# Half of each key page's transfer issued by ScalarE instead of SyncE, in a hybrid decoder layer in float32

## The chip, the cores and the metric

The kernel runs on one core of one Trainium2 chip. The metric is the device time of one execution in microseconds (us). Of the kernel before there are three runs, with a median of 1896.72 us (1895.01 to 1905.65).

## What is computed

One layer of a decoder with two kinds of tokens: 272 of a prompt (16 learned meta tokens and 256 others) and 32 samples (8 sequences of 4 new tokens, each with 2048 tokens of cached keys and values, in 16 pages of 128 tokens). All is float32. Cut to what matters here:

```python
z = rms_norm(x) @ w_in                    # q | k | v | conv pair, 5120 columns
k_past = cache_k[page_table]              # 8 sequences x 16 pages x 128 tokens x 1024
v_past = cache_v[page_table]
o = diff_attn(q, [k_past, k], [v_past, v])  # two softmaxes per head, subtracted
c = conformer_conv(u)                     # 31 taps, layer norm, silu
x = x + [rms_norm(o), c] @ w_out
x = x + relu(rms_norm(x) @ w_up)**2 @ w_down
```

The weights are read in 368 chunks of 512 KB. The cached keys and values are 128 pages of 512 KB each, 16 a sequence.

## The kernel before

Each engine has its own stream of instructions, written by hand and executed in that order; semaphores tie them together. SyncE (SP in the profile, SPq for its queue) issues loads of weights and keys, GpSimd (POOL) the loads of cached values.

**Weights.** A visit `n` multiplies all tokens by 512 columns of a weight matrix. Its 16 row tiles come as 8 chunks of 512 KB through four `raw` buffers. Of each chunk ScalarE (ACT) makes the rounded half `w_hi` (`hi(n, j)`, line 925), VectorE (DVE) the rest `w_lo` (`lo(n, j)`, line 1252), and TensorE (PE) does three products per tile with them (`products`, lines 547 to 549). There are only two buffers of `w_hi` and `w_lo`.

**Keys.** `load_keys(s, j)` on SP reads the page's number from SBUF (line 316), waits until its buffer is free and issues four DMAs of 128 KB, one per quarter of the page's columns (line 322). There are 8 page buffers. DVE transposes each page (line 1388); after four pages, a group, PE computes their scores (`score`, line 626), and ACT copies them out (`group`, line 985), which lets DVE take the group's maximum. A score also sets free the four buffers for the pages two groups on. After the fourth group come the maximum over all, five exponentials on ACT (line 1014), and in the next body their transposition (`turn_probs`), the copies `pT` and the products with the values (line 674).

**Bodies.** The work is paired by `body(ks, vs, n)`, of 16 steps `j`: keys of sequence `ks`, values of sequence `vs` (the one before), and visit `n`. In the order of the engines:

- bodies 0 to 4 (keys of sequences 0 to 4) run with visits 5 to 9 of `w_in`; body 0 has no values. At step j = 4, 8, 12 PE does a score, then the products of two row tiles with the chunk it already has, and at step j + 2 it needs the chunk that ACT casts right after `group` and DVE finishes in `lo`. DVE does its `lo` of that step ahead of its next transposes.
- bodies 5 and 6 run with the prompt's attention and the convolution: ACT has `stage_q`, `p_exp`, `p_copy`, `sub_square` and `sub_root`, DVE the 31 taps (line 1363), `p_max` (line 1479) and `p_diff`.
- body 7 runs with the convolution's layer norm; the last body has only values. Then follow the output projection and the MLP, from about 930 us to the end, in which no key is loaded.

Bodies 1 and 2, 3 and 4, and 5 and 6 are iterations of loops (`Fori`) on ACT.

Of the kernel before, what the change touches and what calls it, by code (L numbers as in the profile page):

```python
# [11 lines left out]
ds = bass.ds  # L12
# [7 lines left out]
N_SEQ = 8  # L20
# [6 lines left out]
KT = D // P  # L27
# [7 lines left out]
N_PAGES = 16  # L35
# [10 lines left out]
QD = 32  # L46
NB = P // QD
# [3 lines left out]
SG = 4  # L51
KS = 2 * SG
NG = N_PAGES // SG
# [32 lines left out]
def build_step(nc, x_prompt, x_sample, cache_k, cache_v, state_conv, page_table, meta_tokens,  # L86
# [4 lines left out]
    with ctx:  # L91
        def sb(name, shape, dt=F32):
            return ctx.enter_context(nc.sbuf_tensor(name, shape, dt))
# [10 lines left out]
        def sem(name):  # L104
            return ctx.enter_context(nc.semaphore(name))
# [13 lines left out]
        pages_sb = sb("pages_sb", [1, N_SEQ * N_PAGES], I32)  # L119
# [71 lines left out]
        pages_in = sem("pages_in")  # L191
        raw_in = [sem(f"raw_in{r}") for r in range(RAW)]
        k_in = [sem(f"k_in{r}") for r in range(KS)]
# [7 lines left out]
        x_turned = sem("x_turned")  # L201
        a_hi_ok = sem("a_hi_ok")
        a_lo_ok = sem("a_lo_ok")
        set_t = sem("set_t")
# [85 lines left out]
        k_pages = kin.rearrange("n p h d -> n p (h d)")  # L290
        v_pages = kout.rearrange("n p h d -> n p (h d)")
        st = state_conv[0]
        n_phys = k_pages.shape[0]
# [3 lines left out]
        def w_chunk(w, row, col):  # L297

            return w[ds(row, CK * P), ds(col, VC)].rearrange("(k p) n -> p k n", p=P)

        block = ctx.enter_context(nc.Block())


        @block.sync
        def _(sp):
# [8 lines left out]
            def load_keys(s, j, used=True):  # L314

                r = sp.value_load(pages_sb[0:1, ds(N_PAGES * s + j, 1)], min_val=0, max_val=n_phys - 1)  # L316
                slot = j % KS
                rows = k_pages[ds(r, 1)].rearrange("a (r g) (b e) -> (a r) g b e", g=NB, b=NB)
                if used:
                    sp.wait_ge(sc_mm, NG * s + j // SG - 1)  # L320
                for b in range(NB):
                    sp.dma_start(k_page[QD * b:QD * (b + 1), slot].rearrange("p g q c -> p g (q c)"), rows[:, :, b, :])\  # L322
                      .then_inc(k_in[slot], 16)


            xp = x_prompt[0]
# [21 lines left out]
            def body(ks, n=None, nxt=None, first=False):  # L348

                for j in range(N_PAGES):  # L350
                    load_keys(ks, j, not first or j >= KS)
                    if n is not None and j % 2 == 1:
                        c = (j - 1) // 2 + RAW
                        if c < NC:
                            load_w(n, c, w_src(n, c))
                        else:
                            load_w(n + 1, c - NC, nxt(n + 1, c - NC))
# [33 lines left out]
            for g in range(4):  # L391
                cols = slice(VC * g, VC * (g + 1))
                for i in range(3):
                    b = 3 * g + i
# [523 lines left out]
        def _(act):  # L918
            fn = nc.scalar.activation

            def hi(n, j):

                act.wait_ge(raw_in[j % RAW], 16 * (NC // RAW * n + j // RAW + 1))
                free(act, n, j)
                nc.scalar.copy(w_hi[:, j % SPL], raw[:, j % RAW]).then_inc(hi_ok, 1)  # L925
# [48 lines left out]
            act.wait_ge(lam_v, 2)  # L974
            fn(lam_exp[:], lam_sum[:], ACT.Exp).then_inc(lam_a, 1)

            def body(ks, vs, n, beside=None, after=None):


                def group(g):  # L980

                    act.wait_ge(sc_mm, NG * ks + g + 1)
                    if vs is not None:
                        act.wait_ge(pt_mm, NG * vs + g + 1)
                    nc.scalar.copy(s_rows[:, SG * P * g:SG * P * (g + 1)].rearrange("p (j c g) -> p j c g", j=SG, g=NB),  # L985
                                   aux[:, g % 2, :].rearrange("p (j g c) -> p j c g", j=SG, g=NB)).then_inc(s_ev, 1)

                for j in range(N_PAGES):
                    if vs is not None and j in (0, 2):
                        act.wait_ge(pt_mm, NG * vs + j + 1)  # L990
                        nc.scalar.copy(pT[:, :, SG * j:SG * (j + 1)].rearrange("p b j (s t) -> p (j s) b t", t=DEC),
                                       aux[:, 2, :].rearrange("p (k b t) -> p k b t", b=2 * NB, t=DEC)[:, :, 0:NB])\
                            .then_inc(pt_a, 1)
                    if ks is not None and j % SG == 0 and j:
                        group(j // SG - 1)
                    if n is not None and j % 2 == 0 and j:
                        if j < 14:
                            hi(n, j // 2 + 1)
                        else:
                            hi(n + 1, 0)  # L1000
                    if beside:
                        beside(j)
                if beside:
                    beside(N_PAGES)
                if n is not None:
                    hi(n + 1, 1)
                if ks is not None:
                    group(NG - 1)
                    act.wait_ge(nm_ok, ks + 1)
                    for g in range(NG + 1):  # L1010
                        keys = s_rows[:, SG * P * g:SG * P * (g + 1)] if g < NG else s_rows[:, PAST:PAST + N_SMP]
                        act.wait_ge(s_ev, 2 + NG * (ks + 1))
                        act.wait_ge(sn_a, ks + 1)
                        fn(keys, keys, ACT.Exp, bias=neg_max[:, 0:1], accum_out=s_sum[:, g:g + 1]).then_inc(exp_ok, 1)
                if after:
                    after()

            body(0, None, ATT_FIRST)
            with act.Fori(0, Z_VISITS - ATT_FIRST - 1) as s:
                body(s + 1, s, s + ATT_FIRST + 1)  # L1020
            with act.Fori(Z_VISITS - ATT_FIRST - 1, PAIR_V) as s:
                n = s + ATT_FIRST + 1
                body(s + 1, s, n)
                for m in range(MT):
                    act.wait_ge(acc_free, MT + MT * n + m + 1)
                    fn(tmp[:, m, :], tmp[:, m, :], ACT.Exp, scale=-1.0).then_inc(gate_e, 1)

            b = 0
            for base, row, parts in ((16, 0, NAT), (8, 0, NAT), (24, 32, ((T_P - 32, 32), (T_P, N_SMP)))):
                for i, (_, n) in enumerate(parts):  # L1030
                    buf, slot = (v_nat, (i + 1) % 4) if base == 16 else (k_nat, i if base == 8 else i + 2)
# [87 lines left out]
                            act.wait_ge(ln_s, 3 * (c - 3))  # L1119
                        fn(tmp[:, c % 4, 0:T_OUT], z[:, 16 + c, 0:T_OUT], ACT.Exp, scale=-1.0).then_inc(ln_e, 1)  # L1120

            body(N_SEQ - 1, N_SEQ - 2, None, layer_norm)

            def round_conv(j):

# [104 lines left out]
            for b in range(0, 12, 2):  # L1230
                g, i = b // 3, b % 3
                n = P if i < 2 else N_SMP
# [6 lines left out]
        def _(dve):  # L1239
# [53 lines left out]
            for t, (_, n) in enumerate(TOK):  # L1293
                v.tensor_scalar(rb[0:n, t, :], ones[0:n, :], inv[0:n, t:t + 1], None, ALU.mult).then_inc(set_v, 1)
# [440 lines left out]
```

## Time and profile before

| | |
|---|---|
| runs | 1896.72 us median of 3 |
| profiled execution | 1907.8 us, its span 1906.1 us |
| PE, DVE, ACT busy | 83%, 54%, 33% of the span |
| DMA, keys | 512 issues of 128 KB on SP |
| DMA, values | 128 issues of 512 KB on POOL |
| stage with keys | about 181 to 923 us of the span |
| PE clock, mean | 0.90 of full |

The span is from the first to the last instruction of one profiled execution. A row of the timeline gives the start, the duration, the engine and line, what was written and read, the count of instructions merged into it, and in brackets how long the engine had been idle and who released it.

### The profile page before, as it was taken

Reading aid. Unit: us, or ns where it says so; the run is one execution under the profiler, and the core shown is the slowest. Engines: PE = TensorE matmul, PEld = TensorE weight load, DVE = VectorE, ACT = ScalarE, POOL = GpSimd, SP = SyncE. Lnnn points to the kernel's source line nnn. Section 1 sums busy time; section 2 is a strip of 40 time slices with the busy share of each in tenths; the row PEclk is TensorE's granted clock in tenths of the full one; section 3 lists DMA queues with packets and bytes.
Section 4 is the critical chain, followed back from the end, with each engine's and each line's share of the span. In section 5 each row is a group of like instructions: output and inputs, shape, how many; then the busy total and the mean of one; then the engine's idle time right before and its main releaser. Section 6 shows DMA issues by size and latency. Waiting matters only on the chain.

```text
span 1906.1 us, 33966 instructions
## 1 busy us (share of the span) xinstructions
PE 1577.2 (83%) x11299; PEld 1381.4 (72%) x11299; DVE 1037.8 (54%) x1504; ACT 619.9 (33%) x956; POOL 143.5 (8%) x265
## 2 busy tenths in 40 slices
PE   6998776667666644654599999999999999999998
PEld 4998553444444322332279999999999999999998
DVE  3567553444456996977343555444544454445544
ACT  4333121111214222332133544333433343334432
POOL 3000000011012442001100000000000000000000
PEclk9999887888887666767589999999999999999999
DMA  6544679999999453658534555555554555555554
GB/s 183 185 135 144 199 223 259 236 245 254 258 239 241 121 156 89 188 155 242 193 113 153 156 157 165 165 165 165 166 164 165 166 165 164 166 165 165 165 165 136
DMA packets 196609, 340.08 MB, mean 178 GB/s; under 512 B 17531, under 2 KB 83123, under 8 KB 195936
## 3 DMA queue, kind: packets, MB, share of 16 engines
q1 hardware_dynamic: 175888, 267.31, 50.2%
q0 software_dynamic: 20640, 71.86, 12.4%
q8 instruction: 30, 0.49, 0.1%
q14 instruction: 51, 0.42, 0.1%
HBM read 334.00 MB, written 5.96 MB: 178 GB/s over the span
## 4 chain that ended last, share of the span: by engine, by line
PE 60%; SPq 11%; DVE 10%; issue 8%; DMA 8%; ACT 1%; DVEq 1%; POOL 0%; ACTq 0%; POOLq 0%
PE acc L547 18%; PE acc L549 18%; PE acc L548 18%; SPq L322 9%; DMA k_page<-in_cache_k 7%; DVE z L1363 3%; SPq L316 2%; DVE k_page L1388 2%; PE aux L626 1%; DVE tmp L1567 1%; SPq L309 1%; DMA v_page<-in_cache_v 1%; PE acc L565 1%; DVE w_lo L1252 1%; DVE tmp L1502 1%
## 5 line engine op out<-in xcount | busy, mean ns | idle before, releaser
L1252 DVE TENSOR_TENSOR w_lo<-raw,w_hi 128x1024 fp32r<-128x1024 f32 x368 | 449.9, 1223 | 527.6 <-ACT w_hi L925 525.8
L925 ACT CAST w_hi<-raw 128x1024 fp32r<-128x1024 f32 x368 | 385.8, 1049 | 729.9 <-PE acc L549 729.9
L547 PE MATMUL acc<-a_hi,w_hi 128*128 128x288 f32 (+1 forms) x1920 | 590.0, 307 | 31.7 <-DVE w_lo L1252 24.2
L548 PE MATMUL acc<-a_lo,w_hi 128*128 128x288 f32 (+1 forms) x1920 | 578.5, 301 | 0.0
L549 PE MATMUL acc<-a_hi,w_lo 128*128 128x288 f32 (+1 forms) x1920 | 578.3, 301 | 0.0
L547 PEld LDWEIGHTS acc<-a_hi,w_hi 128*128 128x128 f32 x1920 | 368.3, 192 | 73.4 <-issue 36.0
L548 PEld LDWEIGHTS acc<-a_lo,w_hi 128*128 128x128 f32 x1920 | 368.7, 192 | 0.5
L549 PEld LDWEIGHTS acc<-a_hi,w_lo 128*128 128x128 f32 x1920 | 368.8, 192 | 0.0
L549 PE MATMUL acc<-h_hi,w_lo 128*128 128x288 f32 x1024 | 302.2, 295 | 0.0
L548 PE MATMUL acc<-h_lo,w_hi 128*128 128x288 f32 x1024 | 301.5, 294 | 0.0
L547 PE MATMUL acc<-h_hi,w_hi 128*128 128x288 f32 x1024 | 301.1, 294 | 0.0
L1388 DVE STREAM_TRANSPOSE k_page<-k_page 128x1024 f32<-128x1024 f32 x128 | 157.3, 1235 | 177.2 <-DMA k_page<-in_cache_k 177.0
L626 PE MATMUL aux<-k_page,q_cur 128*32 128x512 f32 x512 | 92.8, 862 | 146.4 <-DVE k_page L1388 146.3
L549 PEld LDWEIGHTS acc<-h_hi,w_lo 128*128 128x128 f32 x1024 | 192.1, 188 | 0.0
L547 PEld LDWEIGHTS acc<-h_hi,w_hi 128*128 128x128 f32 x1024 | 192.1, 188 | 0.0
L548 PEld LDWEIGHTS acc<-h_lo,w_hi 128*128 128x128 f32 x1024 | 192.1, 188 | 0.0
L626 PEld LDWEIGHTS aux<-k_page,q_cur 128*32 128x32 f32 x512 | 17.0, 137 | 192.4 <-issue 139.8
L470 POOL DMA_DIRECT2D v_page<-in_cache_v x128 | 68.5, 535 | 791.4 <-PE aux L674 728.9
L1363 DVE SCALAR_TENSOR_TENSOR z<-z,taps x240 | 120.2, 565 | 0.0
L985 ACT COPY s_rows<-aux 128x512 f32<-128x512 f32 x32 | 18.8, 587 | 263.6 <-PE aux L626 263.6
L674 PE MATMUL aux<-v_page,pT 128*16 128x256 f32 x1024 | 92.1, 450 | 10.9 <-DMA v_page<-in_cache_v 10.9
L756 PE MATMUL acc<-ident,prob 128*128 128x128 f32 (+1 forms) x40 | 11.6, 408 | 65.3 <-DVE prob L1491 65.3
(210 smaller groups left out, 1026.8 us busy)
## 6 DMA issues: line engine op xcount, KB each, us to landing
v_page<-in_cache_v POOLq DMA_DIRECT2D x128, 512.0 KB, 7.9
k_page<-in_cache_k SPq DMA_DIRECT2D x512, 128.0 KB, 5.6
raw<-in_w_up SPq DMA_DIRECT2D x128, 512.0 KB, 3.6
raw<-in_w_down SPq DMA_DIRECT2D x128, 512.0 KB, 3.7
raw<-in_w_in SPq DMA_DIRECT2D x80, 512.0 KB, 4.4
raw<-in_w_out SPq DMA_DIRECT2D x32, 512.0 KB, 3.7
x_nat<-in_x_prompt SPq DMA_DIRECT2D x3, 1024.0 KB, 7.9
out<-y_nat SPq DMA_DIRECT2D x8, 256.0 KB, 2.9
```

The costliest lines, as they stand in the source:

```text
L316: r = sp.value_load(pages_sb[0:1, ds(N_PAGES * s + j, 1)], min_val=0, max_val=n_phys - 1)
L322: sp.dma_start(k_page[QD * b:QD * (b + 1), slot].rearrange("p g q c -> p g (q c)"), rows[:, :, b, :])\
L470: pool.dma_start(v_page[:, slot], v_pages[ds(r, 1)].rearrange("a p n -> p (a n)")).then_inc(v_in[slot], 16)
L547: mm(out, wh, ah, start=(kt == 0), stop=False)
L548: mm(out, wh, al, start=False, stop=False)
L549: last = mm(out, wl, ah, start=False, stop=(kt == KT - 1))
L626: last = mm(aux[QD * c:QD * (c + 1), g % 2, :].rearrange("p (k c) -> p k c", c=QD), q_cur[:, 2 * c + half, :], keys[:, :, 2 * c + half, :] ...
L674: last = mm(aux[QD * b:QD * b + HR, 3, 0:2 * P].rearrange("p (a c) -> p a c", a=2), pT[:, b, j, :], v_page[:, j % VR, 2 * P * b:2 * P * (b ...
L925: nc.scalar.copy(w_hi[:, j % SPL], raw[:, j % RAW]).then_inc(hi_ok, 1)
L1252: v.tensor_tensor(w_lo[:, j % SPL], raw[:, j % RAW], w_hi[:, j % SPL].bitcast(F32), ALU.subtract)\
L1363: v.scalar_tensor_tensor(dst, src, w, dst, ALU.mult, ALU.add).then_inc(cv_p, 1)
L1388: v.transpose(keys, keys).then_inc(kt_ok, 1)
```

## The change

SP issues only quarters 0 and 1 of each key page. Quarters 2 and 3 of the first 8 pages are issued by ACT ahead of body 0, after it has computed `lam_exp`; those of the later pages are issued by ACT in `group`, right after it has issued the copy of a group's scores: after groups 0 and 1 the pages 8 to 11 and 12 to 15 of the same sequence, after groups 2 and 3 the pages 0 to 3 and 4 to 7 of the next. ACT reads the page number itself. It needs no new wait, since `group` has already waited for the score that frees the four buffers. Values stay on POOL, and the DMAs are the same in number, size and completion count.

```diff
@@ SP
+        def key_rows(r, b):
+            return k_pages[ds(r, 1)].rearrange("a (r g) (b e) -> (a r) g b e", g=NB, b=NB)[:, :, b, :]
+        def key_quarter(slot, b):
+            return k_page[QD * b:QD * (b + 1), slot].rearrange("p g q c -> p g (q c)")
...
-                for b in range(NB):
-                    sp.dma_start(k_page[QD * b:QD * (b + 1), slot].rearrange("p g q c -> p g (q c)"), rows[:, :, b, :])\
-                      .then_inc(k_in[slot], 16)
+                for b in range(NB // 2):
+                    sp.dma_start(key_quarter(slot, b), key_rows(r, b)).then_inc(k_in[slot], 16)
@@ ACT
+            def load_keys(s, j):
+                r = act.value_load(pages_sb[0:1, ds(N_PAGES * s + j, 1)], min_val=0, max_val=n_phys - 1)
+                for b in range(NB // 2, NB):
+                    act.dma_start(key_quarter(j % KS, b), key_rows(r, b)).then_inc(k_in[j % KS], 16)
+            act.wait_ge(x_turned, KT)
+            act.wait_ge(set_t, 6)
+            act.wait_ge(pages_in, 16)
+            for j in range(KS):
+                load_keys(0, j)
@@ ACT, group(g), behind the copy of scores
+                    if g < NG // 2:
+                        for j in range(SG):
+                            load_keys(ks, KS + SG * g + j)
+                    elif more:
+                        for j in range(SG):
+                            load_keys(ks + 1, SG * g - KS + j)
```

On ACT, in the loop that holds bodies 1 and 2, the copy of a group's scores stood directly ahead of the next cast of weights. Before (a row is a line and an operation; ISA and REGISTER_ALU are waits and sums in registers):

```order
L991 COPY pT<-aux 128x16x4x4
L923 ISA
L914 ISA
L925 CAST w_hi<-raw 128x1024
L982 ISA
L985 COPY s_rows<-aux 128x512
L914 REGISTER_ALU
L925 CAST w_hi<-raw 128x1024
```

At the same place of the changed kernel (its lines are other ones: 985 is now the DMA, 1001 the copy, 929 the cast), the first of the four pages:

```order
L929 CAST w_hi<-raw 128x1024
L998 ISA
L1001 COPY s_rows<-aux 128x512
L983 ISA
L983 TENSOR_LOAD pages_sb
L983 ISA x2
L985 ISA
L985 DMA k_page<-in_cache_k 32x4x256
L985 ISA
L985 DMA k_page<-in_cache_k 32x4x256
```

The seven rows from `L983 ISA` on stand there four times, and only then comes the cast that followed the copy before. The same stands behind the fourth group's copy, ahead of the exponentials.

On SP, in the loop over the same bodies, one load of weights and the page behind it. Before:

```order
L309 DMA raw<-in_w_in 128x2x512
L316 ISA
L316 TENSOR_LOAD pages_sb
L316 ISA x2
L322 ISA
L322 DMA k_page<-in_cache_k 32x4x256
L322 ISA
L322 DMA k_page<-in_cache_k 32x4x256
L322 ISA
L322 DMA k_page<-in_cache_k 32x4x256
L322 ISA
L322 DMA k_page<-in_cache_k 32x4x256
```

And now, up to the next page's number (315 is the load of weights, 322 the page's number, 327 the DMA of keys):

```order
L315 DMA raw<-in_w_in 128x2x512
L322 ISA
L322 TENSOR_LOAD pages_sb
L322 ISA x2
L327 ISA
L327 DMA k_page<-in_cache_k 32x4x256
L327 ISA
L327 DMA k_page<-in_cache_k 32x4x256
L322 ISA
L322 TENSOR_LOAD pages_sb
```

Two DMAs per page are gone from SP; the reading of the page's number stays on SP and stands on ACT too. From the branch into it to the branch back, the loop of bodies 1 and 2 has 40 rows on ACT before and 151 now, that of bodies 5 and 6 has 134 and 245, and SP's loop of bodies 1 to 3 has 206 and 142.

## Rows read from the trace of the kernel before

**Rows 1.** The page's fourth part: the chain that ended last, shares of the span.

```profile
PE 60%; SPq 11%; DVE 10%; issue 8%; DMA 8%; ACT 1%; DVEq 1%; POOL 0%; ACTq 0%; POOLq 0%
```

**Rows 2.** Windows: stretch, its us, busy us by engine, PE clock, DMA share, GB/s.

```profile
206.00:253.00 47.00, 31.84 (x192) 22.51 (x191) 22.16 (x20) 8.69 (x10) 0.00 (x0) 0.83 0.66 196
...
333.00:421.00 88.00, 56.22 (x409) 37.41 (x405) 35.88 (x49) 14.27 (x25) 8.45 (x16) 0.83 1.04 238
```

**Rows 3.** Timeline of ACT: copies of the groups' scores.

```profile
205.90 0.59 ACT L985 COPY s_rows<-aux 128x512 f32<-128x512 f32 x1 [4.46 <-PE aux L626]
...
253.00 0.59 ACT L985 COPY s_rows<-aux 128x512 f32<-128x512 f32 x1 [8.91 <-PE aux L626]
...
588.88 0.59 ACT L985 COPY s_rows<-aux 128x512 f32<-128x512 f32 x1 [10.51 <-PE aux L626]
```

**Rows 4.** Timeline of SP: eight DMAs of keys, two pages, merged in a row.

```profile
360.48 10.70 SPq L322 DMA_DIRECT2D k_page<-in_cache_k  x8
...
375.06 6.50 SPq L322 DMA_DIRECT2D k_page<-in_cache_k  x8
```

**Rows 5.** Chain by time, 360 to 460 us: start, us, what.

```profile
385.97 0.56 SPq L322
...
387.39 0.56 SPq L322
```

**Rows 6.** Line 309 alone: SP's loads of weights, ns min/median/max.

```profile
L309 SPq DMA_DIRECT2D raw<-in_w_up x128: 372/373/373, 1064.5 to 1777.5; - x128
```

**Rows 7.** Timeline of ACT ahead of body 0.

```profile
188.33 0.20 ACT L975 ACTIVATE lam_exp<-lam_sum 1x2 f32<-1x2 f32 x1 [1.70 <-DVE lam_sum L1326]
```

**Rows 8.** Timeline of ACT, DVE and PE: a cast, a `lo`, a transpose, a score.

```profile
206.38 1.05 ACT L925 CAST w_hi<-raw 128x1024 fp32r<-128x1024 f32 x1
...
380.96 1.22 DVE L1252 TENSOR_TENSOR w_lo<-raw,w_hi 128x1024 fp32r<-128x1024 f32 x1 [0.27 <-ACT w_hi L925]
382.11 1.24 DVE L1388 STREAM_TRANSPOSE k_page<-k_page 128x1024 f32<-128x1024 f32 x1
...
249.29 3.64 PE L626 MATMUL aux<-k_page,q_cur 128*32 128x512 f32 x16 [6.34 <-DVE k_page L1388]
```

**Rows 9.** Timeline of ACT, PE and DVE where body 2 follows body 1.

```profile
332.68 0.59 ACT L985 COPY s_rows<-aux 128x512 f32<-128x512 f32 x1 [9.55 <-PE aux L626]
334.44 0.72 ACT L1014 ACTIVATE s_rows<-s_rows,neg_max 128x512 f32<-128x512 f32 x1 [1.18 <-DVE neg_max L1422]
...
339.05 0.31 PE L651 MATMUL aux<-pick_s,s_rows 128*32 128x32 f32 x2
...
348.97 0.39 DVE L1391 COPY pT<-aux 128x256 f32<-128x256 f32 x1
```

**Rows 10.** Timeline of ACT, PE and DVE in bodies 5 and 6.

```profile
662.98 0.59 ACT L985 COPY s_rows<-aux 128x512 f32<-128x512 f32 x1 [2.50 <-PE aux L626]
...
665.35 0.71 PE L744 MATMUL acc<-z,tmp 128*128 x4 [1.14 <-ACT tmp L1044]
...
675.94 0.48 DVE L1479 TENSOR_REDUCE pstat<-acc 128x1 f32<-128x144 f32 x2
```

**Rows 11.** Timeline of ACT and DVE in body 7.

```profile
864.13 0.59 ACT L985 COPY s_rows<-aux 128x512 f32<-128x512 f32 x1 [8.61 <-PE aux L626]
865.83 3.24 ACT L1111 ACTIVATE tmp<-z 128x288 f32<-128x288 f32 x8 [1.11 <-DVE z L1549]
873.80 0.59 ACT L985 COPY s_rows<-aux 128x512 f32<-128x512 f32 x1 [4.72 <-PE aux L626]
874.28 0.51 ACT L928 ACTIVATE rstd<-acc,eps 128x288 f32<-128x288 f32 x1
...
878.58 1.91 DVE L1553 RECIPROCAL rstd<-rstd 128x288 f32<-128x288 f32 x1
...
890.56 1.25 DVE L1388 STREAM_TRANSPOSE k_page<-k_page 128x1024 f32<-128x1024 f32 x1 [2.12 <-DMA k_page<-in_cache_k]
```

**Rows 12.** Chain by time, 400 to 414 us: SP's loop turns back.

```profile
404.74 7.91 issue
```

More of the change, by code:

```diff
@@ L317, in load_keys @@
                 slot = j % KS
-                rows = k_pages[ds(r, 1)].rearrange("a (r g) (b e) -> (a r) g b e", g=NB, b=NB)
                 if used:
                     sp.wait_ge(sc_mm, NG * s + j // SG - 1)
-                for b in range(NB):
-                    sp.dma_start(k_page[QD * b:QD * (b + 1), slot].rearrange("p g q c -> p g (q c)"), rows[:, :, b, :])\
-                      .then_inc(k_in[slot], 16)
+                for b in range(NB // 2):
+                    sp.dma_start(key_quarter(slot, b), key_rows(r, b)).then_inc(k_in[slot], 16)
             xp = x_prompt[0]
@@ L975, in _, with body @@
             fn(lam_exp[:], lam_sum[:], ACT.Exp).then_inc(lam_a, 1)
-            def body(ks, vs, n, beside=None, after=None):
+            def load_keys(s, j):
[7 more added lines that the diff above has]
+                load_keys(0, j)
+            def body(ks, vs, n, beside=None, after=None, more=True):
                 def group(g):
@@ L1120, in layer_norm @@
                         fn(tmp[:, c % 4, 0:T_OUT], z[:, 16 + c, 0:T_OUT], ACT.Exp, scale=-1.0).then_inc(ln_e, 1)
-            body(N_SEQ - 1, N_SEQ - 2, None, layer_norm)
+            body(N_SEQ - 1, N_SEQ - 2, None, layer_norm, more=False)
             def round_conv(j):
```

## The prediction

> **What bounds the kernel now.** I looked first at where keys are loaded (about 181 to 923 us), since the change touches nothing behind it. The chain that ended last [rows 1] gives SP's queue 11% of the span: SP is on the path by issuing, not by moving bytes. The stage isn't of one kind, and the windows tell the parts apart [rows 2]. In body 0, which loads no values, the 16 DMA engines are busy 0.66 at 196 GB/s, and PE, the busiest engine, is busy 31.8 of 47 us: its pace is SP's. In body 2 the DMA share is 1.04 at 238 GB/s and PE is busy 56 of 88 us: DMA is full. The copies of scores [rows 3] give the lengths: from group 0 of body 0 (205.9) to its last group (253.0) 47.1 us, so 15.7 per group, and to the last group of body 4 (588.9) 335.9 us, so 84.0 per body.
>
> Then what SP pays. Two DMAs of one page start 0.75 us apart: of two pages in 6.50 us [rows 4], 0.56 is the last issue and 1.42 the step to the next page with its number [rows 5], and the other six steps share 4.52. Four quarters cost 3*0.75 + 1.42 = 3.7 us a page.
>
> **What the change removes.** SP saves two steps a page, 1.5 us, 24 us a body. In body 0 this could pay. In bodies 1 to 4 it could only bring what DMA leaves, and bytes and packets stay the same.
>
> **What it adds.** On ACT a page costs 0.75 + 1.42 = 2.17 us if ACT issues as SP does, and the four pages behind a score X = 8.7 us. No row shows a DMA issued by ACT. From below, with the issue of weights, 0.37 for 0.56 us [rows 6], a step is 0.19 shorter and X = 7.2; from above, two pages of SP took 10.70 instead of 6.50 us when DMA was behind [rows 4], and with half of such a delay in every group X would be about 10.8. I take 8.7, since the DMAs are the very ones that SP issued. ACT is 33% busy, but its queue is in order: what stands behind the copy waits for X.
>
> **Mid-body groups, bodies 0 to 4.** Behind the copy C stands the cast of the chunk that PE needs two steps later. It starts at C + 8.8 instead of C + 0.5 and ends at C + 9.9 (1.05 [rows 8]); DVE's `lo` ends at C + 11.2 (1.22). DVE does it ahead of the next pages' transposes, so behind it come two transposes, the next `lo` and a last transpose, 3*1.24 + 1.22 = 4.9 us. PE needs as long (two tiles of products and of values). Then the score of 3.64 us and 0.1 to its copy: C + 19.9. Group to group takes 19.9 us, by ACT, DVE and PE and not by keys.
>
> - Body 0: three groups, 59.7 instead of 47.1: +13.
> - Its start: ACT is free at 188.5 [rows 7] and issues eight pages until 205.8. The cast follows, and DVE's `lo` ends at 208.2, ahead of the fourth transpose (209.4) and the score (213.1). The first copy stood at 205.9: +7.
> - Bodies 1 to 4, from a last group to the next body's first: five exponentials stand behind X. The first starts at C + 8.8 instead of C + 1.8 (334.44 - 332.68 [rows 9]), 7.1 us late. PE needs what all five give for its products of the new keys; they stood at C + 6.4 (339.05), and 7.1 us late is C + 13.5. From there to the last work ahead of the next score it took 8.9 to 9.9 us (until 348.97, when DVE starts the last `pT`). With the score that makes 26 us. The body is 26 + 3*19.9 = 86 us against 84.0: +2 each, +8 in all. So the wait for full DMA is replaced by one for ACT: DMA then has slack, which is why I don't add both.
>
> **Bodies 5 to 7.** Behind the last group of body 4 the exponentials and the gates' exponentials come 7 us late: +7. Behind those of bodies 5 and 6 stand the same, then `sub_root` and the next body's `pT`: +7 each, +14. In their three other groups the copies of probabilities, `stage_q`, PE's scores and DVE's `p_max` follow the copy. PE's started 2.4 us behind the copy (665.35 - 662.98 [rows 10]), of which 0.7 is waiting, so C + 10.5 now, and DVE's maxima need its end, about C + 12.5. They stood 13.0 behind the copy (675.94), with DVE on taps in between. This group costs nothing, and others, whose maxima stood nearer (9 to 11 us), cost 1 to 3: +8 over six. In body 7 [rows 11] ACT's squares start at C + 8.8 instead of C + 1.7 (865.83 - 864.13), and the root at C + 8.8 instead of C + 0.5 (874.28 - 873.80): 15.4 us in all. Of this DVE takes in 3.8 us, by which the root was ready (874.8) ahead of its use at 878.58, and 2.1 us of a wait for keys at 890.56: +10. The body issues no keys in its last two groups.
>
> **Sum.** 7 + 13 + 8 + 7 + 14 + 8 + 10 = +67 us: the profiled execution of 1907.8 would be 1975. It lay 11 us above the median of the runs, so against this 1896.7 + 67 = 1964 us.
>
> **A rule weighed.** The windows show DMA at 1.04 with the keys issued by one engine and values by another [rows 2], so a further issuer has nothing to fill in bodies 1 to 4. The Trainium skill (DMA: Bandwidth & Descriptors, "Issuing engines are not separate DMA queues") says that DMAs from several engines run on the same 16 DMA engines and interleave, and that only the sequencer's time is saved. By that rule as by the row, bodies 1 to 4 can't win more than their gaps, and body 0 could.
>
> **Rivals.**
>
> - *ACT pays more* (chance 0.22). DMAs back up, as for SP at 360 us [rows 4], or ACT's loops stall when they turn back. SP's loop of 206 rows cost 7.9 us there [rows 12]; ACT's grow from 40 to 151 and from 134 to 245 rows. Three turns of 7.9 us are 24 us, and X of 10.8 in the 16 groups of bodies 1 to 4 is 34: 1990 to 2022, and up to 2040 with both in full. Against it: SP's 142 rows may fit, and ACT has half as many DMAs underway. The Trainium skill (Runtime: NRT & Kernel Launch, "Instruction fetch mechanics") says that a taken branch whose target isn't among the two pages of 16 KiB held forces a fetch before anything goes on. No row here shows the pages; it speaks for this rival.
> - *Faster* (0.08): SP's issuing was the bound and ACT's hides. This needs a cheap issue on ACT. Each microsecond of X is worth 2 (start) + 3 + 16 + 1 + 2 + 6 + 2 = 32 us of the sum, so it decides at X = 8.7 - 67/32 = 6.6, about 0.5 us a step. With X near 3, body 0 would go at the 13 us of its fastest group (-8), its start gain 3, and bodies 1 to 4 would all run at the 79.7 us of body 1, the shortest (253.0 to 332.68 [rows 3, 9]; -17): 1869. For it speaks SP's 11% [rows 1]; against it that one SP step costs 0.75 and even the weights' issue 0.37 [rows 6].
> - *No change* (0.05): X is about 6.6, or PE's and DVE's waits take in more of it: 1890 to 1906.
> - *My forecast* (0.65): 1920 to 1995.
>
> **How the numbers follow.** The forecast's own range comes from X of 7.2 (-48: 1916) and the loop turns (+24: 1988). The range for all takes in most of the dearer rival: 1918 to 2040. About 0.5% (9.5 us) is what a measurement of this kernel can tell from no change. Slower is 0.65 + 0.22, the same 0.05, faster 0.08.
>
> **What the profile would show.** Right: in bodies 0 to 4 the cast behind a score's copy starts some 9 us after the copy; groups of body 0 stand about 20 us apart; the DMA share of bodies 1 to 4 stays below 1.04; the first exponential stands 9 us behind the last copy; ACT's eight DMAs take 8.7 us with four page numbers; SP waits for scores instead of issuing. Wrong: if the cast comes within 6 us, or if the groups of body 0 are nearer than 15.7 us; if bodies 1 to 4 are far longer than 86 us, then something else than X holds ACT, or keys land later.

## The result and the profile after

The changed kernel takes 1995.3 us (median of 4 runs, 1987.7 to 1999.3) against 1901.2 (4 runs on the same chip, 1895.0 to 1906.0): a ratio of 1.049 (95%: 1.044 to 1.054), 94 us slower. The profiled execution has a span of 1997.6 us, 91.5 more than before.

The page's fourth part, shares of the chain that ended last (before: [rows 1]):

```profile
PE 65%; ACTq 10%; DVE 8%; issue 6%; DMA 5%; ACT 3%; SPq 1%; DVEq 1%; POOL 0%; POOLq 0%
```

SP's queue fell from 11% to 1% and ACT's rose from 0% to 10%. That a queue stands here says that work is issued there on the path. It doesn't yet say whether the issue is too slow or stands in the way of something.

The third and sixth part of the page: the two queues of SP and ACT (packets, MB, share of 16 engines), and their key issues (KB each, us to landing):

```profile
q1 hardware_dynamic: 139024, 233.74, 40.3%
...
q10 hardware_dynamic: 36864, 33.57, 7.5%
...
k_page<-in_cache_k SPq DMA_DIRECT2D x256, 128.0 KB, 6.1
k_page<-in_cache_k ACTq DMA_DIRECT2D x256, 128.0 KB, 7.2
```

ACT's DMAs have a hardware queue of their own (q10). Windows of body 0 (213 to 269) and body 2 (362 to 449), columns as in [rows 2]:

```profile
213.00:269.00 56.00, 34.41 (x196) 28.45 (x192) 21.86 (x20) 8.96 (x11) 0.00 (x0) 0.77 0.55 165
362.00:449.00 87.00, 57.44 (x409) 40.48 (x403) 35.52 (x49) 13.94 (x24) 8.44 (x16) 0.82 1.00 232
```

DMA moves less per us than before, in body 0 above all (165 instead of 196 GB/s, at a share of 0.55 instead of 0.66). There it is not what became the bound. In body 2 (232 instead of 238 GB/s, at a share of 1.00) this view alone leaves it open.

Timeline of ACT around the first score's copy, and where body 1 follows body 0:

```profile
190.43 15.69 ACTq L985 DMA_DIRECT2D k_page<-in_cache_k  x16
206.22 1.04 ACT L929 CAST w_hi<-raw 128x1024 fp32r<-128x1024 f32 x1 [16.61 <-issue]
213.44 0.59 ACT L1001 COPY s_rows<-aux 128x512 f32<-128x512 f32 x1 [6.18 <-PE aux L630]
214.14 7.77 ACTq L985 DMA_DIRECT2D k_page<-in_cache_k  x8
222.01 1.99 ACT L929 CAST w_hi<-raw 128x1024 fp32r<-128x1024 f32 x2 [7.99 <-issue]
...
268.82 0.58 ACT L1001 COPY s_rows<-aux 128x512 f32<-128x512 f32 x1 [0.78 <-PE aux L630]
269.51 7.73 ACTq L985 DMA_DIRECT2D k_page<-in_cache_k  x8
277.37 0.72 ACT L1036 ACTIVATE s_rows<-s_rows,neg_max 128x512 f32<-128x512 f32 x1 [7.97 <-issue]
```

The cast stands 8.57 us behind the copy (222.01 - 213.44), in [rows 3, 8] 0.48. X, the time for which the four pages hold ACT, was forecast at 8.7. The exponentials start 8.55 us behind their copy, in [rows 9] 1.76.

The copies of scores give the stages. Each number below is the difference of two starts in the timeline of ACT; "4 to 5" goes from body 4's last copy to body 5's first, "body 5" from its first to its last.

| us | before | after | more | forecast |
|---|---|---|---|---|
| to the first copy | 205.9 | 213.4 | 7.5 | 7 |
| body 0 | 47.1 | 55.4 | 8.3 | 13 |
| bodies 1 to 4 | 335.9 | 356.1 | 20.3 | 8 |
| 4 to 5 | 45.7 | 52.4 | 6.6 | 7 |
| body 5 | 94.0 | 108.8 | 14.7 | 8 for both |
| body 6 | 76.2 | 89.7 | 13.4 | |
| 5 to 6, 6 to 7 | 36.5, 22.8 | 39.9, 29.7 | 3.4, 6.9 | 14 for both |
| body 7 | 58.1 | 68.6 | 10.4 | 10 |
| the rest | 983.8 | 983.7 | -0.1 | 0 |

A trace is one execution. The runs of one kernel lay up to 31 us apart (of the kernel with one page a step, below: 1848.5 to 1879.5 us), so a difference of some 10 us in a long stage, read from one trace of each kernel, is weak by itself.

### The profile page after: what moved, and what is told of

It reads as the page before. It is cut to its first block, busy times and chain, and to the rows that moved or that the text cites. A ratio compares the mean times of both kernels' runs of the same rounds, so it can differ in the third digit from the quotient of the medians.

```text
span 1997.6 us, 34444 instructions
## 1 busy us (share of the span) xinstructions
PE 1597.4 (80%) x11299; PEld 1409.8 (71%) x11299; DVE 1040.0 (52%) x1504; ACT 621.3 (31%) x957; POOL 143.0 (7%) x265
## 4 chain that ended last, share of the span: by engine, by line
PE 65%; ACTq 10%; DVE 8%; issue 6%; DMA 5%; ACT 3%; SPq 1%; DVEq 1%; POOL 0%; POOLq 0%
PE acc L551 19%; PE acc L553 18%; PE acc L552 18%; ACTq L985 7%; DMA k_page<-in_cache_k 4%; PE aux L630 3%; ACTq L983 3%; DVE k_page L1410 2%; DVE z L1385 2%; DVE w_lo L1274 1%; ACT w_hi L929 1%; ACT s_rows L1036 1%; DVE tmp L1589 1%; PE aux L678 1%; DMA v_page<-in_cache_v 1%
## 5 line engine op out<-in xcount | busy, mean ns | idle before, releaser
L551 PE MATMUL acc<-a_hi,w_hi 128*128 128x288 f32 (+1 forms) x1920 | 600.1, 313 | 107.3 <-DVE w_lo L1274 99.8
L552 PE MATMUL acc<-a_lo,w_hi 128*128 128x288 f32 (+1 forms) x1920 | 586.6, 306 | 0.0
L553 PE MATMUL acc<-a_hi,w_lo 128*128 128x288 f32 (+1 forms) x1920 | 585.5, 305 | 0.0
L551 PEld LDWEIGHTS acc<-a_hi,w_hi 128*128 128x128 f32 x1920 | 376.1, 196 | 147.2 <-DVE w_lo L1274 104.0
L552 PEld LDWEIGHTS acc<-a_lo,w_hi 128*128 128x128 f32 x1920 | 377.1, 196 | 0.5
L553 PEld LDWEIGHTS acc<-a_hi,w_lo 128*128 128x128 f32 x1920 | 376.5, 196 | 0.0
L630 PE MATMUL aux<-k_page,q_cur 128*32 128x512 f32 x512 | 77.1, 730 | 80.5 <-DVE k_page L1410 80.5
L748 PE MATMUL acc<-z,tmp 128*128 x128 | 35.9, 422 | 62.7 <-ACT tmp L1066 62.7
L748 PEld LDWEIGHTS acc<-z,tmp 128*128 128x128 f32 x128 | 30.2, 319 | 74.1 <-issue 74.1
## 6 DMA issues: line engine op xcount, KB each, us to landing
v_page<-in_cache_v POOLq DMA_DIRECT2D x128, 512.0 KB, 7.0
raw<-in_w_up SPq DMA_DIRECT2D x128, 512.0 KB, 3.5
raw<-in_w_down SPq DMA_DIRECT2D x128, 512.0 KB, 3.7
raw<-in_w_in SPq DMA_DIRECT2D x80, 512.0 KB, 3.8
raw<-in_w_out SPq DMA_DIRECT2D x32, 512.0 KB, 3.7
```

Source lines behind the costliest of these rows:

```text
L551: mm(out, wh, ah, start=(kt == 0), stop=False)
L552: mm(out, wh, al, start=False, stop=False)
L553: last = mm(out, wl, ah, start=False, stop=(kt == KT - 1))
L630: last = mm(aux[QD * c:QD * (c + 1), g % 2, :].rearrange("p (k c) -> p k c", c=QD), q_cur[:, 2 * c + half, :], keys[:, :, 2 * c + half, :] ...
L748: mm(acc[:, i, k0:k1], q_st[:, i, P * blk:P * (blk + 1)], z[:, ds(8 + h, 1), PAD + k0:PAD + k1].rearrange("p a t -> p (a t)"), start=True, ...
```

## The experiments

Two theories stood after the result. **A:** ACT's queue is in order, and the work behind the four pages waits for them. **B:** the keys themselves come late, since a page is complete only with its last quarter and two issuers now have to come to it. Diffs are against the changed kernel where nothing else is said. The three runs that follow, and the one that moves only the last group's pages, share the same runs of before (median 1902.8 us).

**ACT reads, SP issues.** SP issues all quarters again, and ACT only reads page numbers in the place of its DMAs.

```diff
-                for b in range(NB // 2):                       # SP
+                for b in range(NB):
...
                 r = act.value_load(...)                        # ACT
-                for b in range(NB // 2, NB):
-                    act.dma_start(...)
+                for _ in range(3):
+                    act.value_load(...)
```

> SP issues all four quarters again, as before the change. At every place where the change made ScalarE issue the DMAs of four pages, ScalarE only reads page numbers, three per page and 12 per group (24 ahead of body 0), and does nothing with them. At about 0.7 us a read this holds its queue for some 8.4 us a group, nearly what the DMAs did (8.6). Theory A (the loss is the time that ScalarE's queue is held ahead of the cast, the exponentials and the attention's copies, whatever holds it): 1.04 to 1.055 of before. Theory B (the loss comes from keys split over two rings, so that a page is whole later): as before, 0.995 to 1.005, since all keys come from SP again.

1.027 (1.021 to 1.032), 1954.1 us. Timeline of ACT at the first group:

```profile
208.06 0.58 ACT L1000 COPY s_rows<-aux 128x512 f32<-128x512 f32 x1 [4.46 <-PE aux L630]
214.78 1.99 ACT L929 CAST w_hi<-raw 128x1024 fp32r<-128x1024 f32 x2 [6.14 <-issue]
```

The time lies between what the two theories gave (1.04 to 1.055, and 0.995 to 1.005), since a read was cheaper than expected: ACT was held for 6.7 us instead of 8.6, with no DMA of its own, and the kernel lost 51 us. Against the changed kernel 1.85 us less of X are 43 us less of loss, 23 us for each (the prediction's sum has 32). So a held queue is enough for a loss of this kind: every quarter came from SP here, and B isn't needed for it.

**One page a step.** ACT issues one page in each of the steps j, behind the cast, instead of four behind each copy; ahead of body 0 it issues four.

```diff
-            for j in range(KS):
+            for j in range(SG):
                 load_keys(0, j)
...  in group(g), behind the copy
-                    if g < NG // 2:
-                        for j in range(SG):
-                            load_keys(ks, KS + SG * g + j)
-                    elif more: ...
...  at the end of each step j
+                    if ks is not None and j < N_PAGES - SG:
+                        load_keys(ks, SG + j)
+                    elif ks is not None and more:
+                        load_keys(ks + 1, SG + j - N_PAGES)
```

> The same DMAs on ScalarE and SP as in the change, but ScalarE issues one page's two quarters at the end of each of a body's 16 steps, behind its cast or attention work of that step, instead of four pages right behind a score's copy. Ahead of body 0 it issues four pages, not eight. Nothing stands between the copy and the cast or between the copy and the exponentials. Theory A: 2.2 us a step fit beside PE's work of a step, and the loss is gone: 0.985 to 1.01 of before. Theory B: keys are split as in the change, 1.03 to 1.05. If long loops on ScalarE are what costs, this kernel has them too and stays over 1.01.

0.977 (0.969 to 0.986), 1860.7 us: the same DMAs from the same two engines, faster than before. Timeline of ACT in body 1:

```profile
300.00 0.59 ACT L1001 COPY s_rows<-aux 128x512 f32<-128x512 f32 x1 [5.41 <-PE aux L630]
300.48 1.05 ACT L929 CAST w_hi<-raw 128x1024 fp32r<-128x1024 f32 x1
300.88 3.46 ACTq L985 DMA_DIRECT2D k_page<-in_cache_k  x4
304.55 1.04 ACT L929 CAST w_hi<-raw 128x1024 fp32r<-128x1024 f32 x1 [3.01 <-PE acc L553]
```

The cast follows its copy directly, and the next had to wait for PE anyway (3.01 us). The copies give 38.0 us for body 0 (47.1 before) and 293.4 for bodies 1 to 4 (335.9); each later stage is within 2.2 us of before. B is out: split pages came early enough for a kernel that is faster than theory A had expected (0.985 to 1.01). That the gain lies in bodies 1 to 4 contradicts my reading that DMA was full there, which is taken up below.

**One quarter on ACT**, three on SP (`range(NB - 1)` and `range(NB - 1, NB)`), in the places of the change:

> SP issues quarters 0 to 2, ScalarE only quarter 3, at the places of the change: four pages hold ScalarE for 4 x 1.4 = 5.7 us instead of 8.6. Theory A: body 0's groups about 17 us apart (19 to 20 in the forecast, 15.7 before), first exponential 4 us late instead of 7, bodies 1 to 4 back at DMA's pace: 1.008 to 1.022 of before, less than two thirds of the loss. Theory B: half as much of each page on the second ring, half the loss or more, 1.025 to 1.045.

1.007 (1.004 to 1.011), 1913.5 us, just under what A gave. X is 5.5 us here (copy 205.59, cast 211.05). With X of 8.6, 6.7 (no DMA) and 5.5 the loss is 94, 51 and 11 us: it grows with the time held. The price of a microsecond can't be read from the three alone, though, since the one with reads has all its keys on one queue and the others have them on two: of the 40 us between 6.7 and 5.5, 16 are in bodies 1 to 4 (337.5 and 321.8 us), where the second queue gains by itself, as shown below.

**Behind the exponentials.** Only the last group's four pages move, to the end of the body.

```diff
                     nc.scalar.copy(s_rows[...], aux[...]).then_inc(s_ev, 1)
+                    if g < NG - 1:
+                        ahead(g)
...  behind the exponentials and after()
+                if ks is not None:
+                    ahead(NG - 1)
```

> As the change, but what ScalarE issues for the fourth group of a body stands behind the five exponentials and the work that closes the body, not ahead of them. Theory A: ends of bodies 4, 5 and 6 give back about 7, 3 and 7 us, and of the 7 us at each of bodies 0 to 3 about half is given back (the next body's first pT copy now waits): 1.03 to 1.04 of before. Theory B: unchanged at about 1.049.

1.036 (1.031 to 1.041), 1967.8 us. Stages: 6 to 7 came back to 23.0, 5 to 6 to 37.5, bodies 1 to 4 to 324.0 from 356.1; body 0 (54.9), body 5 (108.7) and body 6 (89.6) stayed. From 4 to 5 nothing came back (51.6), since the four pages still stood ahead of the gates' exponentials. So the waits behind the last group could be taken away by themselves, and those behind the others stayed.

**Four pages, behind the work.** The same burst of four pages, but behind the cast and, in bodies 5 to 7, behind the attention's work of the step; the last group's at the end of the body. Eight pages ahead of body 0, as in the change.

```diff
                     if beside:
                         beside(j)
+                    if ks is not None and j % SG == 0 and j:
+                        ahead(j // SG - 1)
...
+                if ks is not None:
+                    ahead(NG - 1)
```

> The change with one reordering: ScalarE still issues four pages at once, but at the end of the step in which the scores were copied (behind the cast or the attention's copies), and behind the exponentials for the fourth group. The queue is held as long as in the change, 8.6 us a group. Theory A in its sharper form (not the held time costs, but what is queued behind it): in bodies 0 to 4 the cast that follows is needed only some 10 us later, in bodies 5 and 6 the next exponentials 13 us behind the copy, so nearly nothing is lost: body 0 at 38 to 42 us, bodies 1 to 4 below before, bodies 5 and 6 within 3 us of before, the gates' exponentials behind body 4 some 5 us late, 0.98 to 0.995. If the held time itself costs wherever it stands: 1.02 or more.

0.994 (0.991 to 0.998), 1894.5 us, with 10 runs against 23 of before (1903.2). Timeline of ACT in body 1:

```profile
279.26 0.59 ACT L1001 COPY s_rows<-aux 128x512 f32<-128x512 f32 x1 [4.63 <-PE aux L630]
279.74 1.05 ACT L929 CAST w_hi<-raw 128x1024 fp32r<-128x1024 f32 x1
280.13 7.69 ACTq L985 DMA_DIRECT2D k_page<-in_cache_k  x8
```

ACT issues the same eight DMAs in the same time (7.69 us), and the loss of 94 us is gone, by their place alone. This is the sharpest form of A: what stands behind the four pages sets most of the price. It isn't free, though. In this trace bodies 1 to 4 took 294.6 us, 41 less than before, as with one page a step, and this gain covers what the held queue still costs: the first copy stands at 212.6 (6.7 late), body 0 took 46.6 (38 to 42 were expected), 4 to 5 lost 4.9 and body 7 3.7, while bodies 5 and 6 lost only 1.3 and 0.4. With one page a step the same DMAs gave 1860.7 us, 34 less.

It follows too that the 94 us are what is left of two effects. Against one page a step the change lost 135 us (1995.3 and 1860.7), 63 of them in bodies 1 to 4.

**The change in bodies 5 to 7 only**, one page a step in bodies 0 to 4. In bodies 5 to 7 the four pages stand behind a group's copy; those of the last group go one by one in the first steps of the next, so that body ends are free.

```diff
                         group(j // SG - 1)
+                        if beside:
+                            for i in range(SG):
+                                page(j + i)
...
+                    if ks is not None and (j < SG or not beside):
+                        page(j)
```

> One page a step in bodies 0 to 4; in bodies 5 to 7 the DMAs of groups 0 to 2 stand right behind the copies of scores as in the change, those of group 3 are spread over the next body's first four steps. It prices the six groups in the middle of bodies 5 and 6, for which the forecast had 8 us. If this term alone was too small and its size is local, body 5 and body 6 (from the first to the last copy) are 12 to 16 us longer each than before, and body 7 about 10, with the steps between bodies as before: 35 to 40 us over the kernel with one page a step, about 0.995 to 1.0 of before. If the 28 us came from keys late out of bodies 1 to 4, bodies 5 and 6 lose under 5 us each.

1.001 (0.998 to 1.003), 1905.7 us. Body 5 took 109.4 (+15.4), body 6 90.2 (+13.9), body 7 68.9 (+10.8); 4 to 5, 5 to 6 and 6 to 7 stood within 0.7 us of before. So what bodies 5 and 6 lost in the change is local to their groups and wasn't handed on by a late start.

**Where the gain of spread pages is from.** Two theories: **I**, SP has fewer issues and its time was the bound; **II**, keys, and with them weights, get through sooner with a second queue. The four runs that follow share their runs of before (median 1899.9 us). First before with SP's page number computed instead of read, so that its page step is shorter; this loads other pages' keys than the reference's, so the samples' outputs differ.

```diff
-                r = sp.value_load(pages_sb[0:1, ds(N_PAGES * s + j, 1)], min_val=0, max_val=n_phys - 1)
+                r = N_PAGES * s + j
```

> The kernel before, but SP computes the number of a key page (16 times the sequence plus the page) instead of reading it from the table, so the keys are those of other pages. All quarters stay on SP and on one ring; a page costs SP about 3.0 us instead of 3.7. Theory I (SP's issuing time is what bodies 0 to 4 wait for, even where the DMA share reads 1.04): body 0 about 40 instead of 47 us, bodies 1 to 4 about 78 instead of 84 on average, 0.98 to 0.99 of before. Theory II (one page a step gained because two rings move keys faster than one): bodies 1 to 4 stay at 82 to 86 us, at most body 0 gains, 0.995 to 1.0.

0.988 (0.984 to 0.993), 1881.0 us. Body 0 fell to 39.0, nearly all that it gained with spread pages (38.0), but bodies 1 to 4 only to 329.1 from 335.9 (the traced execution, 1893.9 us, was the longest of its four). Then spread pages, with SP slowed by two more reads of each page number:

```diff
+                for _ in range(2):
+                    sp.value_load(...)
                 r = sp.value_load(...)
```

> The kernel with one page a step on ScalarE, quarters split over two rings, but SP reads each page's number three times instead of once, 0.65 us each, so that a page costs it about 3.5 us, nearly the 3.7 of before. Theory I: bodies 1 to 4 go back from 73 to 80 to 84 us, 0.995 to 1.005 of before. Theory II: they stay at 73 to 76 us, 0.975 to 0.985.

0.987 (0.980 to 0.994), 1869.8 us. Body 0 took 44.1, so most of its gain was gone; bodies 1 to 4 took 309.2, still 26.6 less than before. SP was slowed to nearly its old pace: in body 0 a load of weights and two pages took it 7.1 to 8.0 us, and 7.8 to 8.3 in before. The time lies between what theory I (0.995 to 1.005) and theory II (0.975 to 0.985) gave. How one queue differs from two there, the issues themselves show. Of line 322 and 327 in 253 to 560 us, ns min/median/max, in before:

```profile
L322 SPq DMA_DIRECT2D k_page<-in_cache_k x239: 563/564/4368, 254.4 to 559.4; - x120
```

in the kernel with computed numbers:

```profile
L322 SPq DMA_DIRECT2D k_page<-in_cache_k x237: 560/564/4985, 253.0 to 555.9; - x119
```

and in the slowed one (its line 329):

```profile
L329 SPq DMA_DIRECT2D k_page<-in_cache_k x131: 563/572/652, 253.8 to 559.6; - x131
```

On one queue an issue was held up to 4.4 or 5.0 us. Of those of over 0.8 us there were 19 in before (23 us above 0.56 in sum) and 39 with computed numbers (52 us), none in the slowed one. This fits that a faster SP on one queue gained so little in bodies 1 to 4. By these traces I holds for body 0, and II for a good part of the gain in bodies 1 to 4, up to 26.6 of 42.5 us. The share is rough: it rests on one trace of each kernel, and the intervals of computed numbers (0.984 to 0.993) and of one page a step (0.969 to 0.986) overlap. That the gain itself is there, the traces of five kernels show, in which ACT issues two or three quarters out of the casts' way in bodies 1 to 4, at SP's full pace: 41 to 50 us.

**Three quarters** and **one quarter** on ACT, one page a step:

> One page a step, with quarters 1 to 3 on ScalarE (2.9 us a step) and quarter 0 on SP (1.4 us a page). Theory I: SP was no longer what two quarters waited for, so bodies 1 to 4 stay at 70 to 74 us, and ScalarE's longer step shows a little in bodies 5 and 6 (2 to 5 us each): 0.975 to 0.99. Theory II: more bytes on the second ring than on the first, no further gain either.

0.974 (0.970 to 0.979), 1852.5 us.

> One page a step, with only quarter 3 on ScalarE (1.4 us a step), quarters 0 to 2 on SP (2.9 us a page). Theory I: between before and two quarters, bodies 1 to 4 at 76 to 80 us, 0.985 to 0.993. Theory II: a second ring is there, but carries a quarter of the keys; the same.

0.989 (0.983 to 0.994), 1873.8 us; SP's issues were held 21 times again. Both are under 1, but the intervals of one page a step with two quarters (0.969 to 0.986) overlap with both, so only one against three is told apart.

**SP starts, ACT goes on.** Three quarters on ACT, but SP issues all quarters of the first four pages, so that ACT's casts ahead of body 0 don't wait.

```diff
-                for b in range(NB // 2):
+                for b in range(1 if used or j >= SG else NB):
...
-            for j in range(KS):
-                load_keys(0, j)
```

> One page a step with quarters 1 to 3 on ScalarE, but SP issues all quarters of the first four pages, and ScalarE none ahead of body 0. With three quarters on ScalarE the first copy of scores stood at 213.2 us instead of 205.9, as ScalarE's queue was held. If a held queue is all there was to it, the first copy is back at about 206 and 7 us are gained: 0.968 to 0.973 of before, the fastest so far. If not, 0.974.

0.969 (0.966 to 0.973), 1845.6 us against 1903.2: faster than both kernels, and the fastest here, though its interval overlaps with that of three quarters without this start (0.970 to 0.979). Its first copy stands at 207.0 instead of 213.2. Now it is ACT whose issues are held, up to 5.1 us (30 times over 0.8 us, 38 us above 0.56 in sum), and the kernel is fast all the same. ACT's line in 253 to 560 us:

```profile
L985 ACTq DMA_DIRECT2D k_page<-in_cache_k x193: 571/581/5123, 252.7 to 555.8; - x193
```

## Why the prediction was right, and where its sum was short

The direction and the mechanism held, and the time lay in the range for all (1918 to 2040), 0.3 us past the end of my own forecast's (1920 to 1995). That the range reached further was owed to a rival of whose reasons the profile shows next to nothing. 1995 against 1964 us comes from two terms that were too small (the middle groups of bodies 5 and 6 by 20 us, bodies 1 to 4 by 12), of which two others (body 0, and the ends of bodies 5 and 6) took 8 back. The rest is that the sum of +67 was set on 1896.7 where before's median became 1901.2, and that the medians lie 94 us apart, the traced spans 91.5. Several terms came out near their size by two errors against each other, as said at each.

- **X.** 8.57 us measured, 8.7 forecast. (C below is again the start of a group's copy.) ACT issues as SP does: 0.58 us an issue.
- **Start** (+7.5, forecast 7), **behind body 4** (+6.6, 7) and **body 7** (+10.4, 10) as worked out. The experiments bear out the cause for the placement as a whole (0.994 with the same burst elsewhere), and for body 7 by itself; the start's only by the return of its copy to 207.0. In the start 1.7 of the 7.5 us are the score itself, which took 3.64 us (at 209.73) and 1.92 in before (at 203.91).
- **Body 0** (+8.3, 13). The sum took 3.64 us for a score. Timeline of PE behind the second group:

```profile
229.94 1.92 PE L630 MATMUL aux<-k_page,q_cur 128*32 128x512 f32 x16
```

  The three scores took 1.9 us each here, and PE's work ahead of them 5.1 to 6.2 instead of 4.9, so groups stood 17.7 to 19.2 us apart, not 19.9. The row of 3.64 [rows 8] was body 0's last, and it ran at the lower of the two clocks, behind 6.34 us in which PE had stood idle. The windows of the two scores, of before and after, have a granted clock of 0.50 (1.2 GHz) and 1.00 (2.4 GHz):

```profile
249.30:252.90 3.60, 3.60 (x16) 0.59 (x16) 0.00 (x0) 0.00 (x0) 0.00 (x0) 0.50 0.45 137
```

```profile
229.90:231.90 2.00, 2.00 (x18) 0.52 (x17) 1.25 (x1) 0.00 (x0) 0.00 (x0) 1.00 0.74 231
```

- **Bodies 1 to 4** (+20.3, 8). The first group took 26.1 to 26.6 us, as forecast (26), and the 12 others 20.9 on average instead of 19.9. Up to ACT and DVE the sum was right: PE's products behind the wait start at C + 10.9 to 11.4 (forecast 11.2). From there to the score it has 4.9 us ("PE needs as long"), and this took 6.6 to 9.7, 7.7 on average: the term that was mis-sized. The score took 1.9 instead of 3.64, in all but one of them, and hid 1.7 of these 2.8; in the first groups, too, the score was shorter by 1.7 and the work ahead of it about as much longer. Timeline of ACT and PE in the third group of body 3, and the window from the products to the score:

```profile
504.23 1.99 ACT L929 CAST w_hi<-raw 128x1024 fp32r<-128x1024 f32 x2 [7.94 <-issue]
506.59 0.62 PE L551 MATMUL acc<-a_hi,w_hi 128*128 128x304 f32 x1 [6.19 <-DVE w_lo L1274]
...
506.59:513.81 7.22, 7.22 (x40) 5.72 (x44) 4.59 (x4) 0.00 (x0) 0.53 (x1) 0.61 1.10 238
```

  PE is busy all through, at a granted clock of 0.61: 0.50 up to 512.0, 0.93 behind it. In six of the 12 groups it is so (6.6 to 7.2 us at 0.61 to 0.69). So the products behind PE's idle time run at the lower clock here, where in before it was often the score: 12 of its 20 scores in bodies 0 to 4 took over 3 us, and 2 of 20 do now. In the six others PE stood idle for 1.2 to 3.3 us more ahead of the score, 10.8 in all, until DVE had made its last transpose, and in four of them, the two worst of body 1 (22.4 and 24.4 us) among them, DVE had waited for keys. Timeline of ACT, DVE and PE in the first of these two:

```profile
318.16 1.25 DVE L1410 STREAM_TRANSPOSE k_page<-k_page 128x1024 f32<-128x1024 f32 x1 [7.47 <-DMA k_page<-in_cache_k]
...
323.91 1.99 ACT L929 CAST w_hi<-raw 128x1024 fp32r<-128x1024 f32 x2 [8.32 <-issue]
325.07 1.23 DVE L1274 TENSOR_TENSOR w_lo<-raw,w_hi 128x1024 fp32r<-128x1024 f32 x1 [5.10 <-ACT w_hi L929]
...
331.27 1.25 DVE L1410 STREAM_TRANSPOSE k_page<-k_page 128x1024 f32<-128x1024 f32 x1 [3.82 <-DMA k_page<-in_cache_k]
...
335.37 1.92 PE L630 MATMUL aux<-k_page,q_cur 128*32 128x512 f32 x16 [1.92 <-DVE k_page L1410]
```

  DVE's wait of 7.5 us for a key lay beside ACT's four pages and cost nothing; the one of 3.8 us behind the `lo` came on top of them. So "which is why I don't add both" failed too, in this small part.
- **Mid groups of bodies 5 and 6** (+28.1, 8), the step that failed most. It was counted up to DVE's maxima, and by when these had stood before. Behind them in DVE's order stands `p_take` (its copy `z<-acc`, line 1518), which needs PE's product with `probT`, and `probT` is one more copy of ACT's behind the pages. Timeline of ACT, PE and DVE in body 5:

```profile
711.58 0.59 ACT L1001 COPY s_rows<-aux 128x512 f32<-128x512 f32 x1 [2.50 <-PE aux L630]
712.35 7.68 ACTq L985 DMA_DIRECT2D k_page<-in_cache_k  x8
...
717.36 3.54 DVE L1385 SCALAR_TENSOR_TENSOR z<-z,taps  x8
...
720.46 0.37 ACT L1086 COPY probT<-acc 128x256 f32<-128x256 f32 x1 [8.30 <-issue]
...
722.21 1.21 PE L748 MATMUL acc<-z,tmp 128*128 x4 [8.95 <-ACT tmp L1066]
...
723.89 0.31 DVE L1501 TENSOR_REDUCE pstat<-acc 128x1 f32<-128x144 f32 x1 [1.85 <-PE acc L751]
725.17 0.31 DVE L1501 TENSOR_REDUCE pstat<-acc 128x1 f32<-128x144 f32 x1 [0.97 <-PE acc L751]
726.86 0.29 DVE L1518 COPY z<-acc 128x128 f32 x1 [1.38 <-PE acc L770]
```

  And of DVE in body 5 of before:

```profile
669.73 5.12 DVE L1363 SCALAR_TENSOR_TENSOR z<-z,taps  x8
...
676.34 0.27 DVE L1496 COPY z<-acc 128x128 f32 x1
```

  In one group DVE, the busiest engine of these bodies (92.7 of the 109 us from 677 to 786), sat idle three times, 4.2 us in all, and the group was 4.3 us longer than before; in before the trace shows DVE without a gap from 662 to 698, over two groups, with the take at C + 13.4 (676.34 against the copy at 662.98 [rows 10]) instead of C + 15.3 here. Six groups at 28.1 us are 4.7 each. The first maximum stood at C + 12.3, as forecast (12.5), but "this group costs nothing" was read from when the maxima stood before, not from when DVE could have taken them: here it was ready at C + 10.5, since its eight taps ahead took 3.5 us and not 5.1. So 2.8 of the 4.2 us were lost at the maxima and 1.4 at the take. Why taps take 3.5 us at one time and 5.1 at another wasn't looked into. With the four pages behind the attention's work bodies 5 and 6 took 95.4 and 76.6 us (94.0 and 76.2 before), which bears out the place as the cause.
- **Ends of bodies 5 and 6** (+10.3, 14). 6 to 7 lost the 7 us. 5 to 6 lost 3.4: there DVE's loop turns back, and DVE stood for 8.6 us in before and for 4.8 now, released by nothing that the profile shows, so part of the delay lay beside it. Before, then after:

```profile
746.34 0.79 DVE L1381 COPY q_cur<-q_sel 32x32 f32 x4 [8.59 <-issue]
...
801.88 0.49 DVE L1526 SCALAR_TENSOR_TENSOR z<-z,vec,tmp 128x256 f32 x1
807.16 0.79 DVE L1403 COPY q_cur<-q_sel 32x32 f32 x4 [4.79 <-issue]
```

- **The rivals.** "ACT pays more" would be 1990 to 2022, and the time lay in that interval, but not by its reasons: X was 8.6 and only one turn of ACT's loops, from body 5 to 6, left a gap of its own (3.0 us, ahead of 803.05). "Faster" was to begin at X = 6.6; with 5.5, and three of four quarters still on SP, there was a loss of 11 us. It missed that the place decides more than X does.
- **The rule weighed.** I read a DMA share of 1.04 as full and took the bound of -17 us for bodies 1 to 4. The placement hid this, and the spread pages show that it was wrong: 42.5 us less with two quarters, 50.1 in the fastest. The sum came near all the same, because in the change the pace of these bodies was set by ACT's hold and not by DMA: there the mistake had no price. The rule of the Trainium skill (DMA: Bandwidth & Descriptors, "Issuing engines are not separate DMA queues"), by which another issuer saves only sequencer time, agrees for body 0 (39.0 by a faster SP, 38.0 by two issuers), not for bodies 1 to 4 (329.1 against 293.4).

## What to carry to other kernels

A DMA on a computing engine costs less by what it takes than by what stands behind it in that engine's queue: write down the next instruction behind each issue and who waits for it, down to the second and third wait of the engine that is busiest. Two or three issues at a time, in gaps in which the engine waits anyway, were worth 2 to 3% here, four pages ahead of a cast cost 5%. A DMA share near 1 isn't a proof that the bytes are the bound; look for issues that take several times their median, and test what the stage moves with a second queue. Held issues are a hint and no more: the fastest kernel here has 30 of them on ACT.

## What was unexpected of the hardware

From 253 to 560 us the DMA share was 1.01 to 1.07 at quite different rates, 247 to 285 GB/s, in nine of these kernels. Windows of that stretch, before:

```profile
253.00:560.00 307.00, 209.98 (x1504) 140.60 (x1504) 143.77 (x198) 54.84 (x96) 30.08 (x57) 0.84 1.01 247
```

one page a step:

```profile
253.00:560.00 307.00, 226.86 (x1689) 154.86 (x1688) 162.87 (x221) 68.95 (x121) 38.46 (x74) 0.87 1.04 283
```

and one page a step with SP slowed:

```profile
253.00:560.00 307.00, 220.55 (x1621) 147.01 (x1624) 150.24 (x201) 57.28 (x98) 32.73 (x62) 0.85 1.03 269
```

Two queues from SP and ACT moved 283 GB/s where one moved 247, at nearly the same share; with computed page numbers on one queue it was 251, at 1.07. Why an issue is held on one queue (how many DMAs or bytes it takes in before that) wasn't measured and stays open. So does whether the order in which keys, weights and values get through has a part in the gain, and whether a second queue would bring as much if the pages were fewer and larger DMAs.
